# Hybrid decoder layer: sequences in halves of 1024 tokens, the feed-forward of one half inside the mixers of the next

### What is the reference?

```python
def hybrid_layer(x, ...):
    h = rmsnorm(x, norm1_g)
    proj = h @ w_in
    ...                                    # q, six k/v of 2 groups, gates, gdn q k v z b a
    o_cmp, p_cmp = nsa_compressed(q, k_cmp, v_cmp, ...)     # 127 blocks of 32 tokens, stride 16
    idx = nsa_select_indices(p_cmp, T)                      # top 8 of 32 blocks of 64 tokens
    o_slc = nsa_selected(q, k_slc, v_slc, idx)
    o_win = nsa_window(q, k_win, v_win)                     # 512 tokens back
    o_nsa = rmsnorm(g0 * o_cmp + g1 * o_slc + g2 * o_win)   # 8 heads of 64
    o_gdn = gdn_mixer(...)     # causal conv of 4 taps, silu, gated delta rule in chunks of 64, 4 heads of 128
    x = x + concatenate([o_nsa, o_gdn]) @ w_out
    h = rmsnorm(x, norm2_g)
    return x + (silu(h @ w_gate) * (h @ w_up)) @ w_down     # 1024 -> 2816 -> 1024

out = rmsnorm(hybrid_layer(x, ...), final_g)
```

### Which lines change?

The unit of all stages becomes half a sequence (1024 tokens, four units on a core). Keys, values and compressed values stay in SBUF for both halves of a sequence; the recurrent state, three columns of the convolution and 16 tokens of the compression input are carried over. The feed-forward of units 0 to 2 is no stage any more: its normed input goes to DRAM, and its steps (8 gate or up matmuls, or 7 to 8 down matmuls) are taken from a third stream inside the mixers of the next unit. The feed-forward of unit 3 follows at the end. Feed-forward weights are converted to bf16 in DRAM once, by DMA during unit 0, and read in bf16 after that. In a filled mixer the scores, outputs and recurrence have two PSUM banks each and the fill two. In the fill, silu is written as a tanh and two VectorE operations.

```diff
@@ units and schedule
+NU = 2 * NSEQ
+TU = T // 2
+NL = TU // 128
-def nsa_schedule():
+def nsa_schedule(half):
-    for k in range(-1, 8):
+    for k in range(-1, 4):
+        c = 2 * half + k // 2
...
@@ PSUM banks of scores, attention outputs, recurrence
-    STB = [0, 1, 2]
-    OUTB = [3, 4]
-    RECB = [5, 6, 7]
+    BANKS = {False: ([0, 1, 2], [3, 4], [5, 6, 7]), True: ([0, 1], [2, 3], [4, 5])}
+    FILLB = [6, 7]
+    def banks(u):
+        return BANKS[u > 0]
-    NPERIOD = NT + 2
+    NPERIOD = NL + 2
@@ the third stream
+    DPARTS = [(0, 8), (8, 15), (15, 22)]
+    FILL = []
+    for b_ in range(2):
+        if b_:
+            FILL += [None] * 6
+        for fc_ in range(NFC):
+            FILL += [("gate", b_, fc_), ("up", b_, fc_)]
+        for n_ in range(8):
+            if n_ == 4:
+                FILL += [None] * 2
+            FILL += [("down", b_, n_, part_) for part_ in range(3)]
+    FILL += [None] * 6
+    FILL_FROM, FILL_TO = 6, 204
+
+    def fill_steps(half):
+        if not FILL_FROM <= half < FILL_TO:
+            return 0
+        at = half - FILL_FROM
+        span = FILL_TO - FILL_FROM
+        return (at + 1) * len(FILL) // span - at * len(FILL) // span
+
-    def mixers(e, s, attn, head, back, scan):
+    def mixers(e, s, attn, head, back, scan, fill):
         tiles = attn(e, s)
+        more = fill(e, s - 1)
...
-                for _ in range(SHARE[half]):
+                for _ in range(share[half]):
                     next(tiles)
+                for _ in range(fill_steps(half)):
+                    next(more, None)
                 next(third, None)
...
+    def pe_fill(e, w):
...
+            if step and step[0] in ("gate", "up"):
+                kind, b, fc = step
+                side = int(kind == "up")
+                fh_in.wait_ge(e, (w, b))
+                fwgu_in[2 * (fc % 2) + side].wait_ge(e, (w, b, fc))
+                if fc:
+                    f_dve.wait_ge(e, (("gated", "act")[side], w, b, fc - 1))
...
+                for kc in range(8):
+                    m_ = mm(e, ps[FILLB[side]][:], fwgu[2 * (fc % 2) + side][:, kc * 128:(kc + 1) * 128], fhT[:, kc, :], kc == 0, kc == 7)
+            elif step:
+                _, b, n, part = step
...
+                for fc in range(*DPARTS[part]):
+                    m_ = mm(e, ps[FILLB[n % 2]][:], factT[:, fc, tl * 128:(tl + 1) * 128], fwd[:, fc, :], fc == 0, fc == NFC - 1)
+            yield
+    def act_fill(e, w):
...
+                act(e, fsg[:], ps[FILLB[0]][:], AF.Tanh, scale=0.5).then_inc(*f_act.up(("tanh", w, b, fc)))
+    def dve_fill(e, w):
...
+                stt(e, fsg[:], fsg[:], 1.0, ps[FILLB[0]][:], ALU.add, ALU.mult).then_inc(*f_dve.up(("gated", w, b, fc)))
...
+                stt(e, factT[:, fc, :], fsg[:], 0.5, ps[FILLB[1]][:], ALU.mult, ALU.mult).then_inc(*f_dve.up(("act", w, b, fc)))
...
@@ loads and stores around the output stage
     def pool_out(e, s):
-        for u in range(3):
-            pool_load_wgu(e, s, u)
+        if s + 1 < NU:
+            pool_load_first(e, s + 1)
+    def sp_store_h2(e, u, b):
+        o_dve.wait_ge(e, ("hT", u, 4 * b + 3))
+        e.dma_start(out=h2_d[u, b].rearrange("p (k t) -> p k t", k=8), in_=hT2[:, :, b * 512:(b + 1) * 512]).then_inc(*h2_out[b].up(u, 16))
...
@@ programs (PE; the other engines alike)
-        for s in range(NSEQ):
-            pe_proj(e, s)
+        for u in range(NU):
+            pe_proj(e, u)
...
-            mixers(e, s, pe_attn, pe_head, pe_back, pe_scan)
+            mixers(e, u, pe_attn, pe_head, pe_back, pe_scan, pe_fill)
...
-            pe_ffn(e, s)
-            barrier(e, "pe", ("ffn", s))
+        pe_tail(e)
```

More of the change, by code:

```diff
@@ L117, in nsa_schedule @@
     n = 0
-    for k in range(-1, 8):
-        tiles = [(k + 1, (h, 0, 0, 0, 0, 3, True, True)) for h in range(4)] if k < 7 else []
-        plan = [(k, item) for item in nsa_plan(k // 2, k % 2)] if k >= 0 else []
-        half = len(tiles) + len(plan) // 2
+    for k in range(-1, 4):
+        c = 2 * half + k // 2
+        tiles = [(k + 1, (h, 0, 0, 0, 0, 3, True, True)) for h in range(4)] if k < 3 else []
+        plan = [(k, item) for item in nsa_plan(c, k % 2)] if k >= 0 else []
+        middle = len(tiles) + len(plan) // 2
         if plan:
@@ L266, in build_program @@
     vca = [sb(f"vca{g}", [128, 97], BF16) for g in range(2)]
+    QK = sb("QK", [128, 8, TU], BF16)
     G0 = sb.at
[L268 to L302, removed]
+    gq = sb("gq", [128, 8, TU], BF16)
+    vtok = sb("vtok", [128, NL, 4, 128], BF16)
+    Z0 = sb.at
+    zT = sb("zT", [128, 4, TU], BF16)
+    M0 = sb.at
+    al = Arena(M0)
     PT = [al(f"PT{i}", [128, 512], BF16) for i in range(NPT)]
@@ L337, in build_program @@
     ofin = t4("ofin", F32)
-    assert al.at <= Q0, (al.at, Q0)
-    wo = Arena(V0, "o")("wo", [128, 8, D], BF16)
-    al = Arena(B0, "o")
+    F0 = al.at
+    al = Arena(F0, "f")
+    factT = al("actT", [128, NFC, 512], BF16)
+    FW0 = al.at
+    fwd = al("wd", [128, NFC, 512], BF16)
+    FX0 = al.at
+    fsg = al("sgt", [128, 512], F32)
+    FH0 = al.at
+    fxt = [al(f"xt{i}", [128, D], F32) for i in range(4)]
+    fst2 = al("stat", [128, 8], F32)
+    F_END = al.at
+    al = Arena(FX0, "f")
@@ new lines, in build_program @@
+    fjunk = al("junk", [128, D], BF16)
+    assert al.at <= FH0
+    al = Arena(FH0, "f")
+    fhT = al("hT", [128, 8, 512], BF16)
+    fwgu = [al(f"wgu{i}", [128, 1024], BF16) for i in range(4)]
+    al = Arena(G0)
+    KV = al("KV", [128, 4, TU + 16], BF16)
+    rt = [al(f"rt{i}", [128, 14, 16], F32) for i in range(2)]
+    graw = al("graw", [128, NL, 32], F32)
+    ge = al("ge", [128, NL, 28], F32)
+    hidk = [al(f"hidk{g}", [128, 64], BF16) for g in range(2)]
+    cum = al("cum", [128, 16 * NL], F32)
@@ new lines, in build_program @@
+    gind = al("gind", [128, 4 * NL, 2], F32)
+    grem = al("grem", [128, 4 * NL], F32)
+    w1 = al("w1", [128, 2, 16, 128], BF16)
+    w2 = al("w2", [128, 192], BF16)
+    posT = al("posT", [128, 2, 16], BF16)
+    assert al.at <= Z0
+    al = Arena(Z0)
+    tok = [al(f"tok{i}", [128, 1024], BF16) for i in range(2)]
+    n_hn = [al(f"n_hn{i}", [128, D], BF16) for i in range(2)]
+    assert al.at <= M0
+    al = Arena(M0, "n")
+    hT = al("hT", [128, 8, TU], BF16)
+    n_junk = al("junk", [128, D], BF16)
@@ L360, in build_program @@
[L360 to L368, removed]
+    o_stat = al("stat", [128, NL, 2], F32)
+    assert al.at <= F0
+    hT2 = Arena(G0, "o")("hT2", [128, 8, TU], BF16)
+    al = Arena(F0, "o")
+    wo = al("wo", [128, 8, D], BF16)
@@ L374, in build_program @@
[L374 to L382, removed]
+    assert al.at <= FX0
+    al = Arena(FX0, "p")
+    n_xt = [al(f"xt{i}", [128, D], F32) for i in range(3)]
+    gwb += [al(f"wb{i}", [128, 1024], BF16) for i in range(1, 4)]
@@ new lines, in build_program @@
+    assert al.at <= F_END
+    al = Arena(KEEP0, "t")
+    t_wd = al("wd", [128, 2, NFC, 512], BF16)
+    assert al.at <= G0
+    t_act = Arena(M0, "t")("act", [128, NFC, TU], BF16)
+    al = Arena(FW0, "t")
+    t_wgu = [al(f"wgu{i}", [128, 1024], BF16) for i in range(6)]
+    assert al.at <= FX0
+    al = Arena(F0, "t")
+    t_sgt = [al(f"sgt{i}", [128, 512], BF16) for i in range(2)]
+    t_x2t = [al(f"x2t{i}", [128, D], F32) for i in range(2)]
+    t_x3t = [al(f"x3t{i}", [128, D], F32) for i in range(2)]
@@ L608, in pe_proj @@
         pe_norm(e, s, 0)
-        for i in range(NT):
+        for i in range(NL):
             tsl = slice(i * 128, (i + 1) * 128)
-            if i + 1 < NT:
+            if i + 1 < NL:
                 pe_norm(e, s, i + 1)
@@ L677, in act_proj @@
         act_norm(e, s, 1)
-        p_pool.wait_ge(e, ("ones", s))
-        for i in range(NT):
+        p_pool.wait_ge(e, "ones")
+        for i in range(NL):
             b = i % 2
-            if i + 2 < NT:
+            if i + 2 < NL:
                 act_norm(e, s, i + 2)
@@ L972, in build_program @@
-    assert done == len(cols)
-    def mixers(e, s, attn, head, back, scan):
+    SHARES = []
+    for sched_, _ in SCHEDS:
+        cols = [(step[4][5] - step[4][4] + 1) * 128 + 120 if step[0] == "st" else 720 for step in sched_ if step[0] in ("st", "gap")]
+        share, done = [], 0
+        for half in range(2 * NSLOT * NPERIOD):
+            upto = sum(cols) * sum(room[:half + 1]) / sum(room)
+            n = 0
+            while done < len(cols) and sum(cols[:done + 1]) <= upto + 1:
+                done += 1
+                n += 1
+            share.append(n)
+        assert done == len(cols)
+        SHARES.append(share)
@@ L983, in mixers @@
                 next(second, None)
-                for _ in range(SHARE[half]):
+                for _ in range(share[half]):
                     next(tiles)
+                for _ in range(fill_steps(half)):
+                    next(more, None)
                 next(third, None)
-                for _ in range(SHARE[half + 1]):
+                for _ in range(share[half + 1]):
```

(190 more changed lines are left out.)

781 lines of the change are left out of this document (387 added, 394 removed).

### Where does the old version spend its time?

How to read it: one execution, slowest core, us unless ns; L and a number is a source line. 1 busy time by engine, 2 the same in 40 slices (tenths; PEclk the granted TensorE clock), 3 DMA queues, 4 the chain that set the end, 5 groups by cost and what they waited for, 6 DMA issues and landing times.

```text
span 2573.1 us, 58218 instructions; the slowest of 8 cores (2560.1 to 2573.1 us)
## 1 busy us (share of the span) xinstructions
PE 2257.4 (88%) x20404; PEld 1260.6 (49%) x20404; DVE 1277.1 (50%) x2665; ACT 1278.1 (50%) x2749; POOL 629.0 (24%) x963
## 2 busy tenths in 40 slices
PE   3889677788978999999989986788889799999997
PEld 2544355566654444444445343566666344444443
DVE  3758767666547222221256785766665551222222
ACT  3768467778963111211156874687789331112111
POOL 1201124455540220011011111345455202201100
PEclk9989889899989999999988997898999899999999
DMA  6302000000018764346341110000000567624422
GB/s 127 113 9 34 9 2 11 6 7 7 11 37 255 127 111 98 106 75 104 110 136 34 26 26 1 6 6 7 11 7 11 146 189 119 111 95 96 79 59 82
DMA packets 65852, 167.85 MB, mean 65 GB/s; under 512 B 8992, under 2 KB 9120, under 8 KB 64800
## 3 DMA queue, kind: packets, MB, share of 16 engines
q0 software_dynamic: 40176, 77.85, 18.9%
q1 hardware_dynamic: 25392, 86.27, 10.0%
HBM read 208.37 MB, written 33.55 MB: 94 GB/s over the span
## 4 chain that ended last, share of the span: by engine, by line
PE 67%; DVE 13%; issue 7%; ACT 7%; DMA 3%; POOL 1%; DVEq 1%; SPq 1%; ACTq 0%; POOLq 0%
PE ps L417 64%; DVE s_gacc L431 4%; ACT s_PT L420 2%; DMA s_oxt<-x 1%; ACT s_gacc L420 1%; DMA s_cbf<-cbf 1%; ACT s_gxbuf L420 1%; DVE s_sm L423 1%; ACT s_gXY L420 1%; ACT s_gq L420 1%; DVEq L59 1%; DVE s_impsum L423 1%; DVE s_selb L428 1%; DVE s_Sst L423 1%; DVE s_m L1126 1%
## 5 line engine op out<-in xcount | busy, mean ns | idle before, releaser
L417 PE MATMUL ps<-s_hT,s_fwgu 128*128 128x512 bf16 x2816 | 613.1, 381 | 4.4 <-DVE s_hT L423 4.4
L420 ACT ACTIVATE s_PT<-ps 128x512 bf16<-128x512 f32 (+3 forms) x1152 | 520.4, 508 | 163.9 <-PE ps L417 157.5
L417 PEld LDWEIGHTS ps<-s_hT,s_fwgu 128*128 128x128 bf16 x2816 | 276.6, 98 | 340.0 <-issue 11.0
L417 PE MATMUL ps<-s_QK 96*128 96x512 bf16 (+3 forms) x1088 | 371.6, 351 | 23.0 <-ACT s_PT L420 19.9
L420 ACT ACTIVATE s_fsgt<-ps 128x512 bf16<-128x512 f32 x176 | 105.1, 597 | 485.3 <-PE ps L417 485.2
L417 PE MATMUL ps<-s_Vtok,s_PT 128*128 128x65 bf16 x3296 | 287.2, 199 | 23.5 <-DVE s_onsa L423 16.4
L417 PEld LDWEIGHTS ps<-s_Vtok,s_PT 128*128 128x128 bf16 x3296 | 222.9, 102 | 123.9 <-issue 49.9
L417 PE MATMUL ps<-s_hT,s_pwb 128*128 128x512 bf16 x1024 | 238.5, 383 | 6.0 <-DVE s_nbeta L427 6.0
L431 DVE SCALAR_TENSOR_TENSOR s_gacc<-s_gxbuf,s_convw,s_gacc 128x512 f32<-128x512 f32 x288 | 214.1, 750 | 55.4 <-ACT s_gacc L420 27.2
L1550 POOL DMA_DIRECT2D s_fwgu<-wg x88 | 47.0, 534 | 761.2 <-PE ps L417 757.0
L423 DVE TENSOR_TENSOR s_factTb<-ps,s_fsgt 128x512 bf16<-128x512 f32 x112 | 77.5, 692 | 309.3 <-PE ps L417 309.3
(11 more groups left out here) (222 smaller groups left out, 3541.4 us busy)
## 6 DMA issues: line engine op xcount, KB each, us to landing
s_fwgu<-wg POOLq DMA_DIRECT2D x88, 256.0 KB, 4.0
s_fwgu<-wu POOLq DMA_DIRECT2D x88, 256.0 KB, 4.8
s_oxt<-x SPq DMA_DIRECT2D x32, 512.0 KB, 9.9
x2s<-s_ox2t SPq DMA_DIRECT2D x32, 512.0 KB, 6.1
s_fx2t<-x2s SPq DMA_DIRECT2D x32, 512.0 KB, 4.2
out<-s_fx3t SPq DMA_DIRECT2D x32, 512.0 KB, 2.9
s_pxt<-x SPq DMA_DIRECT2D x22, 512.0 KB, 4.9
s_fwd<-wd POOLq DMA_DIRECT2D x44, 256.0 KB, 5.9
```

What stands on the lines that cost most here:

```text
L417: return e.matmul(out, lhsT, rhs, start=start, stop=stop, skip_group_check=skip)
L420: return e.activation(out=out, in_=in_, func=func, **kw)
```

### How long did it take before?

| | us |
|---|---|
| median of 3 runs | 2580.02 (2579.2 to 2682.61) |
| profiled execution, its own time | 2574.61 |
| its span (cores 2560.1 to 2573.1) | 2573.1 |
| TensorE busy, share | 2257.4, 88% |
| VectorE busy | 1277.1, 50% |
| ScalarE busy | 1278.1, 50% |
| GpSimd busy | 629.0, 24% |
| mean granted TensorE clock | 0.938 |

### What was expected?

TensorE was taken as busy but not full in mixers. Mixers and feed-forwards fall from 1,886 to 1,736 us, 150 less; added rounds and boundaries cost 60: 2580 - 150 + 60 = 2490 us, range 2,400 to 2,610.

### What happened to the run time?

Change in run time: +8.3%.

The kernel became slower: the ratio of its time to that of the kernel before is 1.083, with a 95% interval of 1.059 to 1.106. Two executions took 2778.3 and 2806.9 us; the profiled one took 2842.0 us because some of its cores ran in a slower state that either kernel shows now and then, so its stretches are read on core 4, one of its two fastest cores, with a span of 2775.7 us. Core 4 of the kernel before has a span of 2562.7 us, so 213 us are to be explained. In the execution of 2778.3 us core 4 took 2760.9 us, so sums that use this span of 2775.7 us are uncertain by about 15 us.

What follows compares the result with a forecast made beforehand.

Steps and rivals of the forecast that it cites:

- What bounds a mixer: Mixer stage before the change: 459 us with TensorE busy 371 us, idle 88 us, granted clock 0.89.
- A mixer holds about 290 us of real work: Whole-sequence mixer: TensorE work left after 80 us of slack in busy time, split 170 late half, 120 early half.
- 80 us of hidden slack: Mixer busy time: score matmuls 0.49 us apart instead of 0.34, over 576 score tiles up to 86 us, taken as 80.
- Two banks for three: Filled mixers: scores and recurrence each keep two PSUM banks for three, meant to be covered by the 90% packing.
- the 90%: Filled mixers: assumed TensorE packing, turning 404 us of work into 449 (late halves) and 354 into 393 (early).
- The first mixer, 205 us: Unit 0's half mixer, which has no fill, was taken to last about 205 us.
- The new boundaries, 30 + 30 us: Two more projection, convolution and output rounds, 15 us each; loads, store and landing at three boundaries, 10 us each.
- The way to the other side: Queues couple three chains through single-buffered fill and two-bank rings; packing 75%, mixers 539, 539, 472, about 2,750 us; slower 0.17.

### Why was the prediction wrong?

The forecast was 2490 us, faster; the kernel became 8.3% slower. The main cause of the measured outcome is that the halved form costs 220 us before anything is interleaved, while the interleaving it was built for comes out at about nothing: it hides about 135 us of feed-forward and pays 128 us for the PSUM banks it takes. The numbers come from runs that leave the interleaved feed-forward out. With three banks kept for scores and recurrence the span was 2075 us, which with the 708 us of the missing feed-forward is 2783, against 2563 before; with two banks each it was 2203, and with the feed-forward in, 2776. All are spans of core 4. The 220 us are 88 in the mixers, 87 in the output stages and 43 in projection and convolution; they include the loads of the next unit, which now fall into the output stages, and the weight conversion.

Taken stage by stage against the forecast, about 160 us were missed in the three filled mixers, 37 in the first mixer and 86 at the stages around them.

**What bounds a mixer.** The prediction said TensorE was busy but not full, with 88 us idle and a low clock in each mixer. That held, and filling it worked as a mechanism: between its start and its end a filled mixer had TensorE 93% busy at a clock of 0.98.

**"A mixer holds about 290 us of real work".** This step failed. The prediction took 80 us of hidden slack out of 371 us of busy time, from matmuls spaced 0.49 us where 0.34 was possible. In the filled mixers the busy time less a feed-forward of 234 us is 208 us in a late half and 153 us in an early one: 361 us for a sequence. Against the kernel before, nearly nothing of the busy time could be given to the fill. Two places in a timeline had been scaled to 576 score tiles. In the whole mixer that they were read from (the first of core 0), two full score matmuls follow each other over exactly four value matmuls and without idle time in only about 40 places, 25 of them at 0.34 to 0.36 us and 12 at 0.47 to 0.49; those 12 are worth 2 us. Elsewhere other matmuls, another number of them, or idle time stands between. With 442 us of TensorE instead of 404, and TensorE busy for 88% of the stage instead of 90% (the prediction's packing), the late mixers took 503 and 502 us (449 forecast) and the early one, at 87%, 446 (393 forecast).

**Two banks for three.** The prediction put this into the 90% and gave it no term. It is a term: 45, 27 and 46 us in the halved mixers without fill. The kernel before, given two and two banks and nothing else, went from 460 to 536 and 539 us a mixer, 160 us for the kernel. In that run's first mixer TensorE was idle 44 us longer, 19 of them in waits for the exponentials, and its busy time for the same matmuls was 32 us longer. How much of this the fill covers again inside a filled mixer was not measured by itself.

**The first mixer, 205 us.** It took 242 us. 12 to 15 of them are the weight conversion beside it, to which the sum gave nothing: where the conversion came only behind this mixer it took 229 us. The rest is that a half mixer is more than its share of a whole one. With three banks and no fill the four take 245 + 266 + 230 + 266 = 1007 us, 88 us more than two whole ones, and the sum held no term for two more starts and ends of a mixer. TensorE is idle for 24 to 25 us in the first and last 20 us together, in a whole mixer as in a half one, which makes about 50 of the 88 us; with the conversion that is 62 to 65, and about 25 are not itemised. In the first 20 us the engine waits for the first selection, and the granted clock there was 0.59, which means that most of that stretch was granted 1.2 GHz and not 2.4; it was 0.60 in a mixer of the kernel before. The Trainium skill, "TensorE: Matmul & The Clock Gate", section "HAM oscillation — how this bites in real kernels", says that waits between bursts drop the clock again and the cost of getting back is then paid each time; this trace agrees, with 0.59 at each of four mixer starts where there were two.

**The new boundaries, 30 + 30 us.** Right in kind, much too small. Output stages cost 87 us more in all (about 24 us at each of three boundaries, where 10 were taken), projection and convolution 43 us more with their filling and draining, in the run without fill and with three banks. In the output stage the chain of waits passes a 4 KB load that needs 15.6 us, a load of x and the landing of the new store. Moving the small load first gained nothing, as the next load took the wait over. Issuing the next projection's weights earlier moved 2.1 MB out of one stage, which became 9 us shorter, and 0.8 MB out of another, which did not. The Trainium skill, "DMA: Bandwidth & Descriptors", section "Queues, rings and completion order", says that each DMA engine consumes the descriptors of one queue in order. The traces agree: behind loads of x on the same queue the 4 KB took 15.6 us, and 3.1 us when issued ahead of them.

**The way to the other side.** The prediction gave slower a chance of 0.17 and its mechanism as queues coupled by single buffers, TensorE busy for only 75% of a filled mixer. The outcome was on that side, and its 2,750 us came near the 2778 measured, but not by that way, so the nearness is luck: TensorE was busy for 87 to 88% of it. The same fill steps put behind the mixers instead of between their slots took 613 us where they take 503 interleaved; 64 of these 110 us are the dearer form of the steps when they run alone, and about 46 are work that the interleaving hides. So coupling three streams paid for itself; the halves and the banks did not.

### What carries over to other kernels?

Price the preparation of an overlap before the overlap: cut the stages and take the buffers away without the new work in them, and add its time as it is now; here that gave 2075 + 708 + 128 us before any gain. The gain itself was about 46 us a mixer, where the kernel before had 88 us of idle time in each. Be slow to count on slack inside busy time, and do not take busy time for pure work either: the same matmuls showed 372 us of it with three banks and 404 with two, and of the 45 us that the fill hid in a late mixer, 20 came out of busy time. Before a spacing read at two places of a timeline is scaled to a whole stage, count how often it occurs. Where every PSUM bank is in use, a stream that takes two of them takes the slack of the others: a third bank for the scores and a third for the recurrence were worth 77 us in 537.

### What did the runs show of the hardware?

A 4 KB load took 15.6 us to land when it was issued behind loads and stores of 512 KB in a stage moving 235 GB/s, and 3.1 us when it was issued first in the same stage (225 GB/s); the stage was no shorter for it. With the weight conversion beside them, unit 0's mixers took 242 to 245 us at a DMA share of 0.44 to 0.47 and a granted clock of 0.71 to 0.78; with the conversion put behind them, 229 us at a share of 0.01 and a clock of 0.80, and the same work in unit 2, with three banks and no fill, 230 us at 0.06 and 0.80. In the first 20 us of a mixer, where TensorE is half idle, the granted clock was 0.59 to 0.61, in the kernel before (0.60), the kernel after (0.59) and the one without the fill (0.59 and 0.61).
